# Softmax exponentials, a square root and the removal keys moved to other places in the instruction order of two engines

## What was changed

On ScalarE, the exponentials of head hh (`exp_act`) go from block 11 + 3 hh, behind its first high part, to the end of block 10 + 3 hh; the scaling stays at block 11 + 3 hh behind the second high part; the square root for the removal key goes behind the shift, the square and `fk` of its block. On VectorE, `removal_key` goes from between the two low parts of its block to behind the second low part, the mixing and the decay sum.

```diff
--- before.py
+++ after.py
@@ -693,12 +693,6 @@
 
             for m in range(3 * RT):
                 hi("rkv", m, 0)
-                if 3 <= m < 3 + RT:
-                    t = m - 3
-                    act.wait_ge(kk_ss, t + 1)
-                    act.activation(kkey[:, t], A4[0][:, 0:T], ACT.Sqrt).then_inc(kk_root, 1)
-                if 11 <= m <= 20 and m % 3 == 2:
-                    exp_act(m // 3 - 3)
                 if m:
                     rkv_shift(m - 1)
                 if 2 <= m < 2 + RT:
@@ -708,9 +702,11 @@
                     if t >= 3:
                         act.wait_ge(kk_done, t - 2)
                     act.activation(fk[:, t % 3], iclr[:, t], ACT.Identity, scale=pp("ka", t, 1), bias=nka[:, t:t + 1])
+                if 3 <= m < 3 + RT:
+                    t = m - 3
+                    act.wait_ge(kk_ss, t + 1)
+                    act.activation(kkey[:, t], A4[0][:, 0:T], ACT.Sqrt).then_inc(kk_root, 1)
                 hi("rkv", m, 1)
-                if 11 <= m <= 20 and m % 3 == 2:
-                    scaled(m // 3 - 3)
                 if m == 2:
                     act.wait_ge(u_pe, 1)
                     for q in range(3):
@@ -752,7 +748,11 @@
                                               ACT.Copy)
                     ins_.then_inc(vtok_done, 1)
                 for hh in range(HPG):
-                    if m == 12 + 3 * hh:
+                    if m == 10 + 3 * hh:
+                        exp_act(hh)
+                    elif m == 11 + 3 * hh:
+                        scaled(hh)
+                    elif m == 12 + 3 * hh:
                         probs_act(hh)
                     elif m == 14 + 3 * hh:
                         values_act(hh)
@@ -941,13 +941,13 @@
                         dve.reciprocal(rl[:], ls[:]).then_inc(sum_done, 1)
                 if m in DECAYED_AT:
                     decayed(DECAYED_AT[m])
-                if m in REMOVAL_AT:
-                    removal_key(REMOVAL_AT[m])
                 lo("rkv", m, 1)
                 if m:
                     rkv_mixed(m - 1)
                 if m in SUMS_AT:
                     decays(SUMS_AT[m])
+                if m in REMOVAL_AT:
+                    removal_key(REMOVAL_AT[m])
                 if m == 5:
                     dve.wait_ge(u_act, 4)
                     dve.tensor_reduce(smx, ss, AX.X, ALU.add)
```

## What the kernel has to compute

```python
def hybrid_layer(x, positions, shift_prev, wkv_prev, kv_pasts, params):
    x = x + swiglu_half_ffn(x, ffn1_norm, ffn1_w_in, ffn1_w_out)
    h = rms_norm(x, mix_norm)
    proj = h @ w_in
    p_rwkv, p_att, p_gate = jnp.split(proj, [D_RWKV_PROJ, D_RWKV_PROJ + 3 * D_ATT], axis=-1)
    o_a, shift_new, wkv_new = rwkv7_mixer(p_rwkv, ...)
    o_b, new_bufs = dilated_attention(q, k, v, ...)
    merged = g_a * (o_a @ w_branch_rwkv) + g_b * (o_b @ w_branch_attn)
    x = x + merged @ w_out
    x = x + swiglu_half_ffn(x, ffn2_norm, ffn2_w_in, ffn2_w_out)

# in rwkv7_mixer
    pm = pf + (p_prev - pf) * f32(mu)                       # token shift
    kk = k * f32(k_k)
    k = k * (1.0 + (a - 1.0) * f32(k_a))
    kk = kk / jnp.maximum(jnp.sqrt(jnp.sum(kk * kk, axis=-1, keepdims=True)), 1e-12)   # removal key

# in dilated_group_attention
    s = jnp.where(valid, q k^T * ATT_HEAD_DIM ** -0.5, NEG_INF)
    p = softmax(s);  o = p @ v
```

## The kernel as it stood

| | before |
|---|---|
| device time, median of 3 | 2373.16 us (2372.22 to 2377.76) |
| profiled execution, its own time | 2373.16 us |
| its span | 2371.2 us |
| mean granted TensorE clock | 0.995 |
| TensorE busy | 2350.4 us (99%) |
| VectorE busy | 1459.4 us (62%) |
| ScalarE busy | 985.7 us (42%) |
| GpSimd busy | 83.1 us (4%) |
| TensorE idle before the first product, for the ones | 12.2 us |

### Profiler output for the unedited kernel

The page is one execution under the profiler, slowest core; times in us unless marked ns, Lnnn a source line. Parts: engine busy times, 40 slices in busy tenths (PEclk is TensorE's granted clock), DMA queues, the critical chain, the costliest instruction groups (busy, mean ns, idle before and its releaser), DMA issues.

```text
span 2371.2 us, 57924 instructions
## 1 busy us (share of the span) xinstructions
PE 2350.4 (99%) x23350; PEld 2319.9 (98%) x23350; DVE 1459.4 (62%) x1996; ACT 985.7 (42%) x1270; POOL 83.1 (4%) x137
## 2 busy tenths in 40 slices
PE   7999999999999999999999999999999999999999
PEld 7999999999999999999899999999999999999999
DVE  6555455555557577677667776766555555545554
ACT  5333343333334544456222336544333333333333
POOL 0000000000002100000000000120000000000000
PEclk9999999999999999899999999999999999999999
DMA  6666566555555845344433636755555555555555
GB/s 238 202 227 210 181 222 241 179 185 178 179 171 181 279 154 187 109 136 142 140 103 112 217 121 188 231 178 180 184 181 182 179 184 179 183 179 179 184 169 170
DMA packets 123043, 428.26 MB, mean 181 GB/s; under 512 B 14344, under 2 KB 20616, under 8 KB 122000
## 3 DMA queue, kind: packets, MB, share of 16 engines
q1 hardware_dynamic: 117504, 393.49, 50.2%
q0 software_dynamic: 5392, 32.61, 4.1%
HBM read 415.17 MB, written 21.33 MB: 184 GB/s over the span
## 4 chain that ended last, share of the span: by engine, by line
PE 93%; DVE 3%; ACT 1%; DMA 1%; DVEq 1%; issue 1%; SPq 0%; ACTq 0%
PE bank L263 29%; PE bank L264 29%; PE bank L265 28%; PE bank L1231 3%; DVE wlo L236 1%; DMA raw<-in_weights 1%; ACT whi L230 1%; PE bank L1387 0%; DMA ones<-in_ones 0%; PE bank L1560 0%; PE bank L1425 0%; PE bank L1367 0%; PE bank L1273 0%; PE bank L1343 0%; DVE cum L1082 0%
## 5 line engine op out<-in xcount | busy, mean ns | idle before, releaser
L236 DVE TENSOR_TENSOR wlo<-raw,whi 128x1024 fp32r<-128x1024 f32 (+3 forms) x794 | 913.7, 1154 | 624.2 <-ACT whi L230 622.2
L263 PE MATMUL bank<-hhi,whi 128*128 128x264 f32 x4048 | 1167.0, 288 | 12.2 <-DMA ones<-in_ones 12.2
L230 ACT ACTIVATE whi<-raw 128x1024 fp32r<-128x1024 f32 (+3 forms) x794 | 792.7, 1001 | 894.5 <-PE bank L265 866.7
L264 PE MATMUL bank<-hlo,whi 128*128 128x264 f32 x4048 | 1150.9, 284 | 0.3 <-issue 0.3
L265 PE MATMUL bank<-hhi,wlo 128*128 128x264 f32 x4048 | 1149.3, 284 | 0.0
L263 PEld LDWEIGHTS bank<-hhi,whi 128*128 128x128 f32 x4048 | 766.2, 189 | 23.5 <-DMA ones<-in_ones 12.2
L264 PEld LDWEIGHTS bank<-hlo,whi 128*128 128x128 f32 x4048 | 766.6, 189 | 0.9
L265 PEld LDWEIGHTS bank<-hhi,wlo 128*128 128x128 f32 x4048 | 762.7, 188 | 0.4 <-issue 0.4
L263 PE MATMUL bank<-mhi,whi 128*128 128x264 f32 x1408 | 399.5, 284 | 0.0
L265 PE MATMUL bank<-mhi,wlo 128*128 128x264 f32 x1408 | 398.9, 283 | 0.0
L264 PE MATMUL bank<-mlo,whi 128*128 128x264 f32 x1408 | 398.9, 283 | 0.0
(11 more groups left out here) (272 smaller groups left out, 1683.4 us busy)
## 6 DMA issues: line engine op xcount, KB each, us to landing
raw<-in_weights SPq DMA_DIRECT2D x666, 512.0 KB, 3.3
raw<-in_weights SPq DMA_DIRECT2D x64, 384.0 KB, 3.1
out_skv<-in_cache POOLq DMA_DIRECT2D x16, 512.0 KB, 3.7
raw<-in_weights SPq DMA_DIRECT2D x32, 256.0 KB, 3.1
raw<-in_weights SPq DMA_DIRECT2D x32, 192.0 KB, 2.5
side<-stg POOLq DMA_DIRECT2D x18, 132.0 KB, 3.6
gates<-side POOLq DMA_DIRECT2D x1, 2376.0 KB, 13.5
x<-in_x SPq DMA_DIRECT2D x4, 528.0 KB, 6.7
```

What stands on the lines that cost most here:

```text
L230: act.activation(whi[:, u % RING, 0:n], raw[:, u % RING, 0:n], ACT.Copy).then_inc(hi_done, 1)
L236: dve.tensor_tensor(wlo[:, s, 0:n], raw[:, s, 0:n], whi[:, s, 0:n].bitcast(F32), ALU.subtract).then_inc(lo_done, 1)
L263: pe.matmul(bank[:, 0:T], hi, xhi[:, k], start=(k == 0), stop=False)
L264: pe.matmul(bank[:, 0:T], hi, xlo[:, k], start=False, stop=False)
```

## Timing with the edit

Run time went up by 0.94%.

The changed kernel takes 2395.33 us (median of 4, 2392.62 to 2396.66) against 2372.69 us for the kernel before (median of 4): a ratio of 1.0094 with a 95% interval of 1.008 to 1.0108, so about 22.6 us more (19 to 26). The forecast was 2387 us, slower by 13.7 us, with 2377 to 2392 as its range: the direction came out, the size did not.

A forecast was written before the change was run, and what follows sets the result against it. The prediction took the VectorE and ScalarE loop from about 1025 us to bound the stage's end, paid at L1133. Exponentials 10.3 us plus removal keys 3.4 us made 13.7 us more, hence 2387 us, range 2377 to 2392.

The forecast's parts named there:

- the loop of VectorE and ScalarE behind block 10: Stage "rkv" from about 1025 us: exponentials before the high part delay low parts for four heads, 10.3 us in total.
- the removal keys of blocks 15 and 20: Blocks 15 and 20: moving the removal key uncovers VectorE waits of some 1.7 us each, 3.4 us together.
- where the lag is paid: End of stage "rkv": TensorE pays all 13.7 us more waiting for VectorE's L1133, where it already waits 2.2 us.
- a wait for the copied probabilities: Stage "rkv": one of TensorE's few recorded waits before the change, 0.4 us.
- blocks 3 to 9 absorb it: Blocks 3 to 9 are paced by TensorE, so their moved removal keys and the moved square root add nothing.
- The way to the other side: Stage "rkv": TensorE's lead and ScalarE's ring waits absorb the lag, the 2.2 us wait goes: 2371 us; faster 0.04.

## Afterwards

### Why the prediction was wrong

**What held: the loop of VectorE and ScalarE behind block 10.** The forecast said that from about 1025 us on the end is set by the chain low part, eviction, shift, high part on these two engines, although TensorE shows almost no waits there, and that a longer chain is paid by TensorE later. With the exponentials moved ahead of the high part alone, the kernel took 10.2 us more; 10.3 were forecast. That agreement is in part luck: the loop itself fell back by 9.3 us (1.1 at the first head, where 2.2 were forecast), and another 1.0 us is the last group of products at a lower granted clock (3.62 us at 0.50 against 2.58 us at 0.75). In the changed kernel VectorE idles 2.92 us for the high part in block 14 where before it idled not at all.

**What held: the removal keys of blocks 15 and 20.** The forecast was 3.4 us, since VectorE's 3.5 us of removal key no longer cover its wait for the high part. With all removal keys moved alone, VectorE's low parts fell back by 3.6 us in these two blocks, and the stretch behind the first scores grew by 4.7 us. With the exponentials and these two keys moved together and everything in blocks 3 to 9 left alone, it grew by 13.2 us (sum forecast: 13.7) and the kernel by 15.2 us (ratio 1.0063, interval 1.0046 to 1.008).

**What did not hold: where the lag is paid.** The forecast put all of it at L1133, the work of VectorE that the first products of the recurrence (L1231) wait for. That wait grew by 1.5 us only (3.74 against 2.25). The rest is paid earlier: at the transposes of the probabilities and at the values TensorE waits 8.0 us in the changed kernel and 0.4 before. The forecast also took that 0.4 us for a wait for the copied probabilities; the trace names VectorE's masking of the next head's scores, a step of the same loop.

**The step that failed: "blocks 3 to 9 absorb it".** The forecast took it that the moved removal keys of blocks 3 to 9 and the moved square root are free, as TensorE paces that part. It is the missing 9 us. In the changed kernel TensorE's time from block 2 to the end of the first scores is 87.02 us against 77.87; in the kernel with the same late moves but no early ones it is 77.93. The forecast had no look at what TensorE itself wants of the moved work. The weight parts are made three units ahead, but TensorE also consumes the square and the square root: the sum of squares at the end of blocks 2 to 9 needs the newest square and that the last sum has been read by the square root, and the first scores need the last square root. Those results are made within the block in which TensorE wants them: before, in block 6, the square ended at 976.23 us and TensorE's sum began at 976.29; in block 10 the last square root was done 1.9 us ahead of the scores. That is the slack, not three units.

- In block 6 the square root, now behind the shift, the square and `fk`, and with a table load of 1.28 us that formerly ran in idle time, makes TensorE wait 3.59 us. With the square root moved alone it is 2.5 us, and the kernel takes 2376.8 against 2370.5 us (ratio 1.0026, interval 1.0016 to 1.0037).
- The removal key, now ahead of the next eviction on VectorE, delays the shift and the square behind it: moved alone, it makes TensorE wait 2.1 us for the square in two blocks, and the kernel takes 8.8 us more, of which the forecast had 3.4.
- Together they meet: the removal key delays the eviction, and the square root now stands behind it. In block 10 the wait is 2.59 us, with the square root moved alone 0.5 us.
- The waits cost clock too. Right behind the wait of block 6 the same products took 6.02 us at a granted clock of 0.56, before 3.62 us at 1.00; right behind the wait of block 10 the scores took 1.61 + 2.76 us, before 0.93 + 1.46. That is 4.4 us. The stretch as a whole shows 3.0 us of it (busy 80.84 against 77.87 us), because the measured execution of the kernel before took 1.5 us longer in block 3, at a lower granted clock, with no wait there (13.67 against 12.16 us).

**The main cause of the 22.6 us.** Work was put ahead of results that another engine wants at once, at two places. In the traces, TensorE lost 22.6 us from block 2 to the chunked recurrence (221.39 against 198.77 us for the two stretches together). 13.5 us of it lie behind the first scores, where the exponentials ahead of the high part are the larger share (10 us alone) and the removal keys of blocks 15 and 20 most of the rest. 9.2 us lie up to them, from the square root and the removal keys of blocks 3 to 9 and the clock behind their waits. Of the 22.6 us, 16.2 are time in which TensorE had no work (18.9 against 2.7 us), and 6.4 are more busy time for the same instructions (202.5 against 196.1 us), which is where the clock shows. That the stage loses just what the medians differ by is chance: the two profiled executions differ by 20.5 us. The parts do not add up exactly either: moved alone, the three cost 10.2, 8.8 and 6.3 us, 25.3 together. With the square root put back alone in the changed kernel, 6.7 us were saved up to the first scores and 2.0 lost again behind them.

**The way to the other side did not come.** It said that TensorE's lead of about 6 us over the low parts and ScalarE's waits would absorb the lag. The lead over the low parts was not what counted: in the changed kernel TensorE waited for a low part 0.6 us, once. It waited for the masked scores and the scaled probabilities, which the same loop makes and where it had no lead (0.4 us of wait at the values before). With the exponentials moved alone, the first added wait comes in block 14, and the lag comes back with each of the four heads.

**What stays open.** Moved alone, the square root costs 6.3 us by the medians, of which a trace shows 3.9: 3.1 up to the first scores, where the two waits are, and 0.8 of a slower last group. That the other 2.4 us are clock is argued from the granted clocks of the runs (0.996 in the profiled one, 0.994 to 0.995 in the others), not shown in a trace. The 2.5 us given back behind the stage were not tried either.

### What to carry to other kernels

When operations change places between in-order engines, look for every consumer of what is now later, not only the one with the long lead: here the weight parts had three units of slack, the sum of squares less than 0.1 us in one block, and the values behind the masked scores none. A bound engine that shows no waits does not mean that the loop beside it has slack; the chain that ended last showed that loop, and its forecast lengthening of 13.7 us came out as 13.2. Put a result that another engine needs soon, and a table load, ahead of a wait that it does not depend on.

### What was not expected of the hardware

The granted clock in this stage differs between executions where TensorE has no wait at all: from block 2 to the end of the first scores it took 77.87 us at a granted clock of 0.89 in the kernel before and 76.34 us at 0.91 with the exponentials moved alone, with the same instructions there and no recorded idle time in either. The whole difference lies in block 3, from the first of 192 small products (L1387) to the next sum of squares. Before, and then with the exponentials moved alone:

```profile
941.31:954.98 13.67, 13.67 (x217) 13.62 (x217) 4.68 (x7) 2.47 (x10) 0.00 (x0) 0.63 0.24 79
```

```profile
941.31:953.46 12.15, 12.15 (x217) 12.10 (x217) 4.69 (x7) 2.48 (x10) 0.00 (x0) 0.72 0.27 90
```

The changed kernel took 12.16 us there, at 0.72. So a difference of 1 to 2 us between two traces of this stage is no effect of a change until the waits say so, and against an execution with the same clock in block 3 the early loss of the changed kernel is 10.7 us (87.02 - 76.34) and not 9.2.
